# Attention heads in pairs in a hybrid attention and RWKV-7 layer on eight NeuronCores

## The chip, the cores and the metric

One Trainium2 chip runs the kernel on all 8 of its cores, one program on each. The time is the device time of the slowest core, in microseconds (us). Every core holds the whole sequence up to its own 64 tokens and computes those 64 tokens of the output, so no core waits for another; they share only the memory.

## What is computed

One post-norm layer over 16 meta tokens and 512 tokens of width 1024. One input projection feeds two head groups: sparse attention (8 heads of 64, the best 132 of 528 keys for every query, chosen by an indexer) and RWKV-7 time mixing (8 heads of 64, a state that is carried from chunk to chunk of 64 tokens). Their outputs go through one output projection, a layer norm, a gated convolution FFN of width 2816 and another layer norm. Everything is fp32. The part of the reference that the change touches is the attention over the chosen keys:

```python
logits = jnp.einsum('bqhd,bqkhd->bqhk', q_b, k_sel) * scale
logits = logits - slopes * dist
logits = jnp.where(sel_ok, logits, -jnp.inf)
p = jax.nn.softmax(logits, axis=-1)
return jnp.einsum('bqhk,bqkhd->bqhd', p.astype(v_sel.dtype), v_sel)
```

The kernel doesn't gather keys. It computes logits against all 528 keys and adds a very large negative number to those that were not chosen. A core has 66 queries: its 64 tokens and the 2 before them, which the convolution needs.

## The kernel before, in words

All engines run lists of steps that one table, `MIXERS`, puts in order. A step is a pair such as `("S", 3)`, and each engine has a function for the kinds of step in which it takes part. Within an engine, instructions run in the order of this table, and semaphores join the engines.

The table is written by `mixers()` (from L190). Its end interleaves two lists with `merged()`: the RWKV steps of four chunk pairs, and the rounds of the key selection followed by attention. `merged()` takes from the list whose share of its own total weight is behind; a round (`top`) weighs 1.3, a step of attention 1.2, and the products of RWKV 1.5 to 3 each.

The steps of one head `h` of attention are:

- `S`: TensorE multiplies queries by keys into a PSUM slot (`logits`, L1940): a product of 512 columns and one of 16. VectorE adds the distance and selection term from `SC` into `Lb` and takes the maximum of each row (`logits`, L1404).
- `E`: ScalarE writes the exponentials to `Pb` and their row sums to `rsum` (`exponentials`, L1062).
- `V`: VectorE inverts the sum and writes a diagonal matrix `diag` of 66 by 66 with it (`inverse_sum`, L1419).
- `T`: TensorE multiplies the exponentials by the diagonal matrix, which normalises and transposes them in five products (`transposes`, L1944); ScalarE copies the result to `PT` in three pieces (`transposed`, L1071).
- `O`: TensorE multiplies the values `vtok` by `PT` in five accumulating products (`values`, L1952); ScalarE copies the result into `att_in` (`attended`, L1082).

`Lb`, `Pb`, `PT` and `diag` have two buffers, for even and odd heads. The even head of a pair has its queries and keys in partitions 0 to 63, the odd one in 64 to 127.

The steps of the RWKV half that lie around these, for chunk pair `p`: `tk` (16 transposes of 128x128 into `TOK`, in two jobs), `ka` (products `KT,Aa`), `u0`, `nu`, `u` (products `TOK,N` in tiles of 32 rows that solve a triangular system by blocks), `kx` (`TOK,KA`), `qg`, `hy` (`TOK`), and `zy` for each chunk `c`, which carries the state: TensorE multiplies `Z` by `GT` and VectorE makes the next `Z` (`state`, L1468). Pair 4, the last, also makes the output rows, through `MR` and `QB`, so its products are more.

Every job of TensorE has one of four PSUM slots, by its place in the order of jobs modulo 4. `begin(job)` makes TensorE wait until the job four places earlier was evacuated. TensorE, ScalarE and VectorE all run strictly in the order of the table.

`run_in` (L1606) issues products of constants whose result is never read. Six stand ahead of `zy` of chunk 2, twelve ahead of the first `u0` of pair 1, and two ahead of each product of pair 4.

Behind the table come `ym` (a mean over the RWKV output), `mix` (the output projection: it starts with the rows of attention, `att_in`), a layer norm and the FFN. Their weights are loaded by SyncE, in pieces that are released by steps of the table.

## Time and profile before

| | us |
|---|---|
| median of 3 runs | 394.79 |
| lowest and highest run | 393.08 and 399.25 |
| profiled execution, device time | 391.03 |
| span of its slowest core, 7 | 389.3 |
| spans of the 8 cores | 379.1 to 389.3 |
| TensorE busy in the span | 326.1 (84%) |
| VectorE busy | 208.8 (54%) |
| ScalarE busy | 126.1 (32%) |

The profile follows core 7, the slowest. Times in it count from the first instruction of the core, so 1.7 us of the 391.03 lie outside the span. PE is TensorE's matrix products, PEld its weight loads, DVE VectorE, ACT ScalarE. PEclk is the granted clock of TensorE as a share of 2.4 GHz: 1.00 is 2.4 GHz, 0.50 is 1.2 GHz. A busy share of PE counts every instant in which some product was in the array, however small its tile.

### The profile page before, as it was taken

How to read it: one execution, taken by the hardware profiler on the slowest of the kernel's cores; microseconds unless marked ns; L12 is line 12 of the kernel's file. 1: busy time of each engine (PE TensorE's matmuls, PEld its weight loads, DVE VectorE, ACT ScalarE, POOL GpSimd, SP SyncE). 2: the span in 40 equal slices, each digit the busy share in tenths (PEclk: the TensorE clock that was granted, in tenths of full speed). 3: DMA queues.
4: the chain of work that ended last, by engine and by line, in shares of the span. 5: the costliest groups of instructions: out<-in, count | busy, mean ns of one | idle time of the engine just before them, and what ended most of it. 6: DMA issues, size and time to landing. Idle time of an engine off the chain costs nothing.

```text
span 389.3 us, 7671 instructions; the slowest of 8 cores (379.1 to 389.3 us)
## 1 busy us (share of the span) xinstructions
PE 326.1 (84%) x3186; PEld 229.4 (59%) x3186; DVE 208.8 (54%) x368; ACT 126.1 (32%) x233; POOL 81.9 (21%) x150
## 2 busy tenths in 40 slices
PE   0148999997889998999259799997988899999991
PEld 0138999883279884867257588886835333344330
DVE  2899521389982289398989865452133204040303
ACT  1565255693052435443111446342300001211100
POOL 5779522005301088860000000000000100000001
PEclk9999999998989998699755599999589899999997
DMA  7952833001951400790597000699607979999001
GB/s 193 261 136 59 221 93 95 2 0 46 240 122 29 112 26 15 227 314 4 125 264 195 0 3 3 195 301 341 249 2 223 330 233 316 303 341 355 6 0 27
DMA packets 41238, 58.47 MB, mean 150 GB/s; under 512 B 13518, under 2 KB 27619, under 8 KB 41205
## 3 DMA queue, kind: packets, MB, share of 16 engines
q1 hardware_dynamic: 40565, 56.29, 48.3%
q10 hardware_dynamic: 640, 1.71, 1.8%
q8 instruction: 25, 0.41, 0.5%
q14 instruction: 8, 0.07, 0.1%
HBM read 56.13 MB, written 1.33 MB: 148 GB/s over the span
## 4 chain that ended last, share of the span: by engine, by line
PE 42%; issue 24%; DVE 21%; DMA 4%; POOL 3%; ACT 3%; POOLq 0%; DVEq 0%; SPq 0%
PE slot L1612 32%; PE slot L1733 3%; DVE SC L1307 3%; DMA xin<-x_rows 3%; DVE m L1304 3%; PE slot L1695 2%; DVE Xi L1400 2%; DVE ptmp L1398 2%; POOL h_tok L752 2%; PE slot L1820 2%; DMA w_raw<-w_in 2%; PE slot L1608 2%; DVE csig L1315 1%; POOL mv L741 1%; DVE TOK L1428 1%
## 5 line engine op out<-in xcount | busy, mean ns | idle before, releaser
L1612 PE MATMUL slot<-hT_hi,w_hi 128*128 128x264 f32 x176 | 52.5, 298 | 0.0
L1612 PE MATMUL slot<-hT_lo,w_hi 128*128 128x264 f32 x176 | 51.5, 293 | 0.0
L1612 PE MATMUL slot<-hT_hi,w_lo 128*128 128x264 f32 x176 | 51.5, 292 | 0.0
L872 POOL TENSOR_TENSOR row_rstd<-row_var,mhalf 128x2 f32<-128x2 f32 (+1 forms) x2 | 2.1, 1066 | 208.8 <-DVE row_var L1540 208.8
L1612 PEld LDWEIGHTS slot<-hT_hi,w_hi 128*128 128x128 f32 x176 | 34.7, 197 | 0.8 <-ACT csig L935 0.4
L1612 PEld LDWEIGHTS slot<-hT_lo,w_hi 128*128 128x128 f32 x176 | 34.8, 198 | 0.0
L1612 PEld LDWEIGHTS slot<-hT_hi,w_lo 128*128 128x128 f32 x176 | 34.7, 197 | 0.0
L1612 PE MATMUL slot<-TOK,N 32*32 32x64 f32 x352 | 20.4, 266 | 10.8 <-DMA N<-blocks_out 6.4
L1645 PE MATMUL slot<-ident,h_tok 128*128 128x128 f32 (+1 forms) x32 | 7.2, 406 | 25.2 <-POOL h_tok L752 25.2
L1612 PEld LDWEIGHTS slot<-TOK,N 32*32 32x32 f32 x352 | 17.2, 139 | 12.3 <-DMA N<-blocks_out 6.6
L500 DVE TENSOR_TENSOR w_lo<-w_raw,w_hi 128x1024 fp32r<-128x1024 f32 x9 | 13.3, 1480 | 17.7 <-ACT w_hi L897 17.6
L1645 PEld LDWEIGHTS slot<-ident,h_tok 128*128 128x128 f32 (+1 forms) x32 | 5.8, 224 | 26.2 <-issue 17.3
L1572 DVE TENSOR_TENSOR tap_terms<-gbuf,parT 128x512 f32<-128x512 f32 (+1 forms) x6 | 3.6, 644 | 32.8 <-ACT gbuf L1153 32.8
L1092 ACT ACTIVATE TOK<-slot 32x512 f32<-32x512 f32 x15 | 8.8, 589 | 34.1 <-PE slot L1612 34.0
L1608 PE MATMUL slot<-mask,ident 128*128 128x128 f32 x104 | 15.4, 299 | 3.0 <-DVE Z L1481 2.4
L1733 PE MATMUL slot<-w_raw,h_win 128*68 128x512 f32 (+1 forms) x32 | 14.3, 596 | 3.5 <-DVE Aa L1323 2.0
L967 ACT ACTIVATE praw<-slot,parT 128x528 f32<-128x528 f32 x9 | 6.3, 702 | 33.4 <-PE slot L1612 33.4
L897 ACT ACTIVATE w_hi<-w_raw 128x1024 fp32r<-128x1024 f32 x11 | 11.6, 1052 | 15.9 <-DMA w_raw<-w_in 15.9
L1608 PEld LDWEIGHTS slot<-mask,ident 128*128 128x128 f32 x104 | 13.8, 207 | 4.0 <-DVE Z L1481 2.5
L815 POOL TENSOR_TENSOR Aa<-Aa,Pp 128x576 f32<-128x576 f32 x4 | 7.3, 1813 | 27.6 <-ACT Pp L1051 19.4
L1526 DVE SCALAR_TENSOR_TENSOR hx<-hx,slot 128x768 f32<-128x768 f32 (+1 forms) x2 | 1.6, 822 | 20.4 <-PE slot L1695 14.6
L1304 DVE MAX8 m<-SC 66x8 f32<-66x528 f32 x17 | 12.0, 706 | 0.5
(361 smaller groups left out, 742.3 us busy)
## 6 DMA issues: line engine op xcount, KB each, us to landing
w_raw<-w_in SPq DMA_DIRECT2D x11, 512.0 KB, 6.3
raw_keys<-w_ffn_up SPq DMA_DIRECT2D x9, 512.0 KB, 9.1
raw_keys<-w_ffn_down SPq DMA_DIRECT2D x7, 512.0 KB, 10.9
raw_parts<-w_ffn_up SPq DMA_DIRECT2D x6, 384.0 KB, 11.8
w_raw<-w_in SPq DMA_DIRECT2D x8, 256.0 KB, 2.9
w_raw<-w_out SPq DMA_DIRECT2D x4, 512.0 KB, 7.1
raw_parts<-w_out SPq DMA_DIRECT2D x4, 512.0 KB, 11.7
raw_pair<-w_ffn_up SPq DMA_DIRECT2D x4, 512.0 KB, 15.9
```

The lines of the kernel that those rows point to most:

```text
L500: eng.tensor_tensor(lo, raw_weights(u), hi, ALU.subtract).then_inc(s("low_pool" if u in POOL_UNITS else "low"), 1)
L752: pool.tensor_tensor(v, v, xin[0:ROWS[i], i, :], ALU.add).then_inc(s("normed"), 1)
L897: A(weight_parts(u)[0], raw_weights(u), ACT.Copy).then_inc(s("high"), 1)
L1092: last = A(of_all(rows, p, 1), by_head(job, rows), ACT.Copy)
L1304: then(V.max(best[:, 0, :], sc))
L1307: then(V.match_replace(sc, best[:, int(taken < 8), :], sc, TAKEN))
L1398: then(V.tensor_tensor(new, N3[:, j + 1:BLK, j:j + 1].to_broadcast([r, w, c]), X3[:, j:j + 1, 0:c].to_broadcast([r, w, c]), ALU.mult))
L1400: last = V.tensor_tensor(X3[:, j + 1:BLK, 0:c], X3[:, j + 1:BLK, 0:c], new, ALU.add)
L1608: pe.matmul(slot(job)[:, 0:P], ident[:, :], mask[:, :], start=True, stop=True)
L1612: last = pe.matmul(dst, a, b, start=n == 0, stop=n == len(pairs) - 1)
L1645: last = pe.transpose(slot(job)[:, P * k:P * k + r], token_rows(i)[:, P * k:P * (k + 1)], ident[0:r, 0:r])
L1733: last = pe.matmul(slot(job)[0:WB, cols], h_win[:, k, :], w[:, cols], start=k == 0, stop=k == KT_D - 1)
```

## The change

Attention runs by pairs of heads `j` = 0 to 3 (`NJ` is 4):

- `S` of an even head now issues the products of both heads, in turn: 512 columns of one, 512 of the other, 16 and 16. It begins by waiting for the slot of the odd head; the step of the odd head issues nothing on TensorE.
- `V` works on a pair: one reciprocal of two sums and two multiplications of `Pb` in place, 66x528 each. `diag` is gone.
- `T` works on a pair: ten transposes against the identity into one slot, five to each of its banks. ScalarE copies both heads with the same three instructions.
- `O` works on a pair: the products of the two heads in turn, into the two halves of the partitions of one slot, and one copy to `att_in`.
- In the table attention has 28 steps in place of 40, in the order S, V, T, O, E with another stagger, and there are 149 jobs in place of 157. `merged()` works with the new total, so the selection rounds and attention stand elsewhere among the RWKV steps.

```diff
@@ attention()
-    for n in range(HEADS + 3):
-        for kind, h in (("S", n), ("V", n - 1), ("T", n - 2), ("O", n - 3), ("E", n)):
-            if 0 <= h < HEADS:
-                steps.append((kind, h))
+    for n in range(NJ + 2):
+        for kind, j in (("S", n), ("V", n - 1), ("T", n - 1), ("O", n - 2), ("E", n)):
+            if 0 <= j < NJ:
+                steps += [(kind, 2 * j), (kind, 2 * j + 1)] if kind in ("S", "E") else [(kind, j)]
@@ exponentials(h), ScalarE
-                    product(act, f"T_{h - 2}")
+                    product(act, f"T_{h // 2 - 1}")
@@ transposed, ScalarE
-                v = slot(job)[:, 0:TILES * WIN].rearrange("p (t q) -> p t q", t=TILES)
-                A(PT[0:ROWS[0], h % 2, 0, :], v[0:ROWS[0], 0], ACT.Copy)
-                A(PT[:, h % 2, 1:LAST, :], v[:, 1:LAST], ACT.Copy)
-                empties(A(PT[0:WIN, h % 2, LAST, :], v[0:WIN, LAST], ACT.Copy), job)
+                v = banks(job, TILES * WIN).rearrange("p b (t q) -> p b t q", t=TILES)
+                A(PT[0:ROWS[0], :, 0, :], v[0:ROWS[0], :, 0], ACT.Copy)
+                A(PT[:, :, 1:LAST, :], v[:, :, 1:LAST], ACT.Copy)
+                empties(A(PT[0:WIN, :, LAST, :], v[0:WIN, :, LAST], ACT.Copy), job)
@@ inverse_sum(h) becomes shares(j), VectorE
-                then(V.reciprocal(rinv[0:WIN, h:h + 1], rsum[0:WIN, h:h + 1]))
-                if h >= 2:
-                    product(dve, f"T_{h - 2}")
-                V.tensor_scalar(diag[0:WIN, h % 2, :], ident[0:WIN, 0:WIN], rinv[0:WIN, h:h + 1], None, ALU.mult).then_inc(s("rinv"), 1)
+                dve.wait_ge(s("exp"), 2 * j + 2)
+                both = slice(2 * j, 2 * j + 2)
+                then(V.reciprocal(rinv[0:WIN, both], rsum[0:WIN, both]))
+                for b in range(2):
+                    last = V.tensor_scalar(Pb[0:WIN, b, :], Pb[0:WIN, b, :], rinv[0:WIN, 2 * j + b:2 * j + b + 1], None, ALU.mult)
+                last.then_inc(s("shares"), 1)
@@ logits, transposes, values, TensorE
-                hr = head_rows(h)
-                end_job(wide(slot(job)[0:WIN, :], qT[hr, h // 2, :], kT[hr, h // 2, :], T), job)
+                if h % 2:
+                    return
+                pair = [(f"S_{h + b}", head_rows(h + b)) for b in range(2)]
+                begin(pair[1][0])
+                for lo, hi in ((0, 512), (512, T)):
+                    for name, hr in pair:
+                        last = mm(slot(name)[0:WIN, lo:hi], [(qT[hr, h // 2, :], kT[hr, h // 2, lo:hi])])
+                        if hi == T:
+                            end_job(last, name)
-                    last = mm(slot(job)[0:ROWS[t], WIN * t:WIN * (t + 1)], [(Pb[0:WIN, h % 2, TCOLS[t]], d)])
+                pe.wait_ge(s("shares"), j + 1)
+                for b in range(2):
+                    for t in range(TILES):
+                        lo = 512 * b + WIN * t
+                        last = pe.transpose(slot(job)[0:ROWS[t], lo:lo + WIN], Pb[0:WIN, b, TCOLS[t]], ident[0:WIN, 0:WIN])
-                terms = [(vtok[0:ROWS[t], t, cols], PT[0:ROWS[t], h % 2, t, :]) for t in range(TILES)]
-                end_job(mm(slot(job)[head_rows(h), 0:WIN], terms), job)
+                for t in range(TILES):
+                    for b in range(2):
+                        cols = slice(HD * (2 * j + b), HD * (2 * j + b + 1))
+                        last = pe.matmul(slot(job)[head_rows(b), 0:WIN], vtok[0:ROWS[t], t, cols], PT[0:ROWS[t], b, t, :],
+                                         start=t == 0, stop=t == LAST)
```

How the order moves is best seen in three places. The first is on TensorE where the selection of keys ends. Before, from `zy` of chunk 1 on (`kT,qT` are logits, `TOK,N` is `u` of pair 2, `mask,ident` the run-in of `zy` 2, `ident,Aa` the first transpose of `tk` 3):

```order
L1612 MATMUL slot<-Z,GT 64x64 x8
L1612 MATMUL slot<-kT,qT 66x512
L1612 MATMUL slot<-kT,qT 66x16
L1612 MATMUL slot<-TOK,N 32x64 x16
L1612 MATMUL slot<-kT,qT 66x512
L1612 MATMUL slot<-kT,qT 66x16
L1608 MATMUL slot<-mask,ident 128x128 x6
L1612 MATMUL slot<-Z,GT 64x64 x8
L1820 MATMUL slot<-ident,Aa 128x128
```

The same place in the changed kernel:

```order
L1612 MATMUL slot<-Z,GT 64x64 x8
L1612 MATMUL slot<-TOK,N 32x64 x16
L1608 MATMUL slot<-mask,ident 128x128 x6
L1612 MATMUL slot<-Z,GT 64x64 x8
L1612 MATMUL slot<-kT,qT 66x512 x2
L1612 MATMUL slot<-kT,qT 66x16 x2
L1820 MATMUL slot<-ident,Aa 128x128
```

The first logits moved behind `u` 2, the run-in and `zy` 2. Job `S_1` now has the slot that `zy_2` had, and both logits wait for it.

The second place is on TensorE around the first transposed shares. Before, from `ka` of pair 3 (`diag,Pb` is `T`):

```order
L1612 MATMUL slot<-KT,Aa 64x64 x16
L1612 MATMUL slot<-TOK,KA 64x64 x16
L1612 MATMUL slot<-diag,Pb 78x66
L1612 MATMUL slot<-diag,Pb 128x66 x3
L1612 MATMUL slot<-diag,Pb 66x66
L1612 MATMUL slot<-TOK,N 32x64 x16
L1612 MATMUL slot<-TOK 64x64 x16
L1612 MATMUL slot<-kT,qT 66x512
L1612 MATMUL slot<-kT,qT 66x16
L1612 MATMUL slot<-TOK,N 32x64 x16
```

In the changed kernel, from the logits of heads 2 and 3 to the start of `zy` 3 and `u` 3 (`ident,Pb` is `T`):

```order
L1612 MATMUL slot<-kT,qT 66x512 x2
L1612 MATMUL slot<-kT,qT 66x16 x2
L1612 MATMUL slot<-TOK,N 32x64 x16
L1612 MATMUL slot<-TOK 64x64 x16
L1958 MATMUL slot<-ident,Pb 78x66
L1958 MATMUL slot<-ident,Pb 128x66 x3
L1958 MATMUL slot<-ident,Pb 66x66
L1958 MATMUL slot<-ident,Pb 78x66
L1958 MATMUL slot<-ident,Pb 128x66 x3
L1958 MATMUL slot<-ident,Pb 66x66
L1612 MATMUL slot<-Z,GT 64x64 x8
L1612 MATMUL slot<-TOK,N 32x64 x16
```

`T` of the first pair moved behind the logits of heads 2 and 3, `nu` 3 and `hy` 2, and stands directly ahead of `zy` 3.

The third place is on VectorE, whose shares these transposes wait for. Before, from the logits of head 3 (`Lb`, `nmax`; `diag` is `V`; `Z` is `zy`; `TOK` of 32 rows is `nu`):

```order
L1415 SCALAR_TENSOR_TENSOR Lb<-SC,slot 66x528
L1417 TENSOR_REDUCE nmax<-Lb 66x1
L1421 RECIPROCAL rinv<-rsum 66x1
L1424 TENSOR_SCALAR diag<-ident,rinv 66x66
L1428 TENSOR_TENSOR TOK<-TOK,slot 32x4x128 x2
L1481 TENSOR_TENSOR Z<-slot,wad 128x256
```

In the changed kernel, from the logits of head 2:

```order
L1414 SCALAR_TENSOR_TENSOR Lb<-SC,slot 66x528
L1416 TENSOR_REDUCE nmax<-Lb 66x1
L1428 TENSOR_TENSOR TOK<-TOK,slot 32x4x128 x2
L1414 SCALAR_TENSOR_TENSOR Lb<-SC,slot 66x528
L1416 TENSOR_REDUCE nmax<-Lb 66x1
L1421 RECIPROCAL rinv<-rsum 66x2
L1423 TENSOR_SCALAR Pb<-Pb,rinv 66x528 x2
L1481 TENSOR_TENSOR Z<-slot,wad 128x256
```

The first `V` of a pair moved behind the logits of the next pair and `nu` 3, and is the last thing ahead of `zy` 3.

## Rows read from the trace of the kernel before

**Rows 1.** The page: busy time, and the granted clock in 40 slices

```profile
PE 326.1 (84%) x3186; PEld 229.4 (59%) x3186; DVE 208.8 (54%) x368; ACT 126.1 (32%) x233; POOL 81.9 (21%) x150
PEclk9999999998989998699755599999589899999997
```

**Rows 2.** Busy time by stretch: us, busy of each engine, PEclk, DMA share, GB/s

```profile
191.00:217.00 26.00, 20.26 (x312) 16.20 (x312) 24.12 (x48) 6.00 (x10) 0.00 (x0) 0.50 0.73 187
217.00:220.00 3.00, 0.59 (x3) 0.49 (x3) 2.84 (x7) 0.60 (x1) 0.00 (x0) 0.50 0.00 0
220.00:224.00 4.00, 4.00 (x32) 3.66 (x32) 2.93 (x5) 1.66 (x4) 0.00 (x0) 0.52 0.02 4
224.00:256.00 32.00, 31.77 (x645) 26.72 (x644) 17.57 (x40) 15.92 (x41) 0.00 (x0) 1.00 0.29 88
256.00:270.00 14.00, 12.48 (x253) 11.02 (x252) 5.92 (x16) 3.68 (x14) 0.00 (x0) 1.00 0.99 308
270.00:285.00 15.00, 13.93 (x105) 9.84 (x107) 1.78 (x5) 3.78 (x12) 0.00 (x0) 0.55 0.62 233
```

**Rows 3.** Timeline of DVE: start, us, what, idle before

```profile
204.23 0.69 DVE L1428 TENSOR_TENSOR TOK<-TOK,slot 128x512 f32<-128x512 f32 x1 [0.85 <-PE slot L1612]
204.84 0.70 DVE L1304 MAX8 m<-SC 66x8 f32<-66x528 f32 x1
...
217.82 0.43 DVE L1309 TENSOR_SCALAR SC<-SC 66x528 f32<-66x528 f32 x1
218.29 0.70 DVE L1310 TENSOR_TENSOR SC<-SC,dist 66x528 f32<-66x528 f32 x1
219.03 0.43 DVE L1481 TENSOR_TENSOR Z<-slot,wad 128x256 f32<-128x256 f32 x1
219.49 0.42 DVE L1485 TENSOR_TENSOR Z<-Z,PL 128x256 f32<-128x256 f32 x1
219.83 0.69 DVE L1415 SCALAR_TENSOR_TENSOR Lb<-SC,slot 66x528 f32<-66x528 f32 x1
```

**Rows 4.** Timeline of PE at the lower clock and its rise

```profile
202.15 1.97 PE L1612 MATMUL slot<-TOK,KA 64*64 64x64 f32 x32 [1.32 <-issue]
...
213.15 1.91 PE L1612 MATMUL slot<-TOK,N 32*32 32x64 f32 x32
214.99 2.11 PE L1612 MATMUL slot<-kT,qT 64*66 64x512 f32 x4
219.51 2.93 PE L1608 MATMUL slot<-mask,ident 128*128 128x128 f32 x12 [2.41 <-DVE Z L1481]
```

**Rows 5.** Timeline of PE at the full clock

```profile
225.49 1.15 PE L1612 MATMUL slot<-kT,qT 64*66 64x512 f32 x4
226.57 0.69 PE L1612 MATMUL slot<-KT,Aa 64*64 64x64 f32 x32
227.09 1.11 PE L1612 MATMUL slot<-TOK,KA 64*64 64x64 f32 x32
228.13 1.14 PE L1612 MATMUL slot<-diag,Pb 66*78 66x66 f32 x10
229.20 1.08 PE L1612 MATMUL slot<-TOK,N 32*32 32x64 f32 x32
...
234.63 0.80 PE L1612 MATMUL slot<-PT,vtok 78*64 78x66 f32 x10
235.36 0.68 PE L1612 MATMUL slot<-Z,GT 64*64 64x64 f32 x16
```

**Rows 6.** Timeline of PE from `kx` of pair 4 to the end of the mixing

```profile
261.60 0.27 PE L1612 MATMUL slot<-TOK,KA 64*64 64x64 f32 x1
...
271.07 0.27 PE L1612 MATMUL slot<-TOK 64*64 64x64 f32 x1 [1.79 <-issue]
...
274.21 2.04 PE L1612 MATMUL slot<-diag,Pb 66*78 66x66 f32 x10
...
277.46 1.12 PE L1612 MATMUL slot<-QB,Z 64*64 64x64 f32 x16
...
280.98 5.77 PE L1695 MATMUL slot<-w_raw,att_in 128*64 128x512 f32 x16
```

**Rows 7.** Timeline of PE in the FFN: two products side by side

```profile
325.62 3.65 PE L1695 MATMUL slot<-raw_pair,own_T 128*64 128x512 f32 x16
```

More of the change, by code:

```diff
@@ L1065, in exponentials, with transposed, attended @@
                 if h >= 2:
-                    product(act, f"T_{h - 2}")
+                    product(act, f"T_{h // 2 - 1}")
                 A(Pb[0:WIN, h % 2, :], Lb[0:WIN, h % 2, :], ACT.Exp, bias=nmax[0:WIN, h:h + 1],
                   accum_out=rsum[0:WIN, h:h + 1]).then_inc(s("exp"), 1)
-            def transposed(h):
-                job = f"T_{h}"
+            def transposed(j):
+                job = f"T_{j}"
                 product(act, job)
-                if h >= 2:
-                    product(act, f"O_{h - 2}")
-                v = slot(job)[:, 0:TILES * WIN].rearrange("p (t q) -> p t q", t=TILES)
-                A(PT[0:ROWS[0], h % 2, 0, :], v[0:ROWS[0], 0], ACT.Copy)
-                A(PT[:, h % 2, 1:LAST, :], v[:, 1:LAST], ACT.Copy)
-                empties(A(PT[0:WIN, h % 2, LAST, :], v[0:WIN, LAST], ACT.Copy), job)
-            def attended(h):
-                evacuate(f"O_{h}", att_in[head_rows(h), h // 2, :], slot(f"O_{h}")[head_rows(h), 0:WIN])
+                if j:
+                    product(act, f"O_{j - 1}")
+                v = banks(job, TILES * WIN).rearrange("p b (t q) -> p b t q", t=TILES)
+                A(PT[0:ROWS[0], :, 0, :], v[0:ROWS[0], :, 0], ACT.Copy)
+                A(PT[:, :, 1:LAST, :], v[:, :, 1:LAST], ACT.Copy)
+                empties(A(PT[0:WIN, :, LAST, :], v[0:WIN, :, LAST], ACT.Copy), job)
+            def attended(j):
+                evacuate(f"O_{j}", att_in[:, j, :], slot(f"O_{j}")[:, 0:WIN])
             def solved(job, p, lo):
@@ L1493, in _ @@
                     "top": select_keys, "scan": scan, "ss": inverse_norms, "ft": features, "rd": decayed_queries, "bo": bonus, "ba": from_b,
-                    "ka": from_k, "br": from_r, "invb": begin_inverses, "inv": invert, "S": logits, "V": inverse_sum, "nu": first_blocks,
+                    "ka": from_k, "br": from_r, "invb": begin_inverses, "inv": invert, "S": logits, "V": shares, "nu": first_blocks,
                     "kx": through_later, "qg": through_chunk, "zy": state}
@@ L1940, in logits, with transposes, values @@
             def logits(job, h):
[L1941 to L1947 removed]
+                if h % 2:
[7 more added lines that the diff above has]
+                            end_job(last, name)
+            def transposes(job, j):
+                pe.wait_ge(s("shares"), j + 1)
[3 more added lines that the diff above has]
+                        last = pe.transpose(slot(job)[0:ROWS[t], lo:lo + WIN], Pb[0:WIN, b, TCOLS[t]], ident[0:WIN, 0:WIN])
+                end_job(last, job)
+            def values(job, j):
+                evacuated(pe, f"T_{j}")
                 for t in range(TILES):
[L1949 removed]
+                    for b in range(2):
+                        cols = slice(HD * (2 * j + b), HD * (2 * j + b + 1))
+                        last = pe.matmul(slot(job)[head_rows(b), 0:WIN], vtok[0:ROWS[t], t, cols], PT[0:ROWS[t], b, t, :],
+                                         start=t == 0, stop=t == LAST)
                 end_job(last, job)
[L1952 to L1956 removed]
             mine = {"p": projection, "pw": window, "pwT": window_transposes, "ssq": query_squares, "sskv": value_squares, "kmean": key_means, "kvar": key_variances,
```

14 lines of the change are left out of this document (2 added, 12 removed).

## Prediction

> **What bounds the kernel now.** I read the busy line and the clock line of the page first, then the chain that ended last, then the stretches by window, then the timelines of TensorE and VectorE. [Rows 1] show TensorE busy for 84% and, in the clock line, a dip to 5 in the middle and another about two thirds in. [Rows 2] place them. From 191 to 217 us VectorE is the bound: 24.12 of 26 us, rounds of the key selection, while TensorE runs small RWKV products at 0.50 of its clock. From 224 to 256 TensorE is busy 31.77 of 32 us at clock 1.00 and is the bound: whatever it no longer does there is time. From 256 to 270 it still fills 12.48 of 14 at 1.00. From 270 to 285 it fills 13.93 of 15 at 0.55. Behind that come the output projection and the FFN, again TensorE nearly without a gap, which the change doesn't touch; I carry them over unchanged. So the question is when `mix` starts, at 280.98 before [rows 6], and at what clock TensorE gets there.
>
> **How the clock behaves here.** TensorE ran at 1.2 GHz from 191 on although it was almost always busy from 204 to 217, and it ran logits twice there (the second at 214.99). It came back to 2.4 GHz only at the end of the window 220 to 224, behind the six products of run-in, 2.93 us from 219.51 on [rows 2, 4]. It then stayed at 2.4 GHz for 46 us of small products without one idle stretch of a microsecond. It went to 1.2 GHz behind the 1.79 us of standstill inside `hy` of pair 4 [rows 6], and full work on small products from 271 to 281 didn't bring it back; the first dense product, `mix`, did. A product costs nearly twice as much at the lower clock: `u` and the like 1.91 against 1.08, logits 2.11 against 1.15 [rows 4, 5].
>
> **The change part by part, work of TensorE.** Priced at the full clock, by start to start in [rows 5]:
> Logits: a head takes 1.08 (225.49 to 226.57), eight 8.6. In turn, the two heads of a pair use different rows of the array. No row shows this for rows of 64 and 512 columns. From one side, 16 products 64x64 in four quadrants take 0.52 (226.57 to 227.09), 33 ns each, where a 64-column product alone would need an eighth of a head's 0.86 for 512, 107 ns: three at a time. And two products side by side in columns take 3.65 for 16 records of 512 [rows 7], 228 ns, against about 430 alone: 1.9 at a time. From the other side, they may not overlap at all. I take 1.15 a pair: saves 4.0; the other end is 0.
> Transposes: a head takes 1.07 in ten records (each product is two passes). A transpose against the identity is one record, so a pair has ten where it had twenty. I take 1.1 a pair: saves 4.2; if weight loads set the pace as they are, this is firm to 0.5.
> Values: 0.73 a head (234.63 to 235.36). Two halves of the columns side by side go 1.9 at a time [rows 7]: 0.75 a pair, saves 2.8; the other end is 0.
> Together 11.0 us of TensorE work at the full clock.
> VectorE: a reciprocal and a 66x66 multiplication, 0.4 a head, become a reciprocal and two 66x528 multiplications of 0.43 [rows 3], about 1.05 a pair: 0.25 us more per pair, hidden, but the wait of each `T` is 0.65 longer. ScalarE has 12 copies fewer for `PT` and 4 fewer for `att_in`, some 1 us less in all, and idles half the time: nothing.
>
> **What moves.** Four waits come of the new order, and they cost more than the work.
> First, the selection. `merged()` puts two rounds between `nu` 1 and `kx` 1 where three were. `kx` 1 was already waited for, 0.85 [rows 3], and TensorE makes it no sooner, so one round (1.54 by the rows) falls behind the wait: the selection ends 1.54 later. `zy` 1 (0.80) now stands ahead of its end too. SC is ready at 221.35 in place of 219.0.
> Second, the first logits. Before, they ran at 211 and 215, under the selection. Now both wait for the slot of `zy` 2, which VectorE empties behind the selection, at 221.8. TensorE has `u` 2 (1.9), the run-in (2.9) and `zy` 2 (1.1) from 211.5 to 217.4 and then stands still for 4.4 us. The run-in, which before was followed by 46 us of work, is now followed by that standstill. I take the clock at 221.8 as 1.2 GHz.
> Third, `T` of the first pair. VectorE does logits of head 2 (1.35), `nu` 3 (1.4), logits of head 3 (1.35), `V` (1.05): 5.15 us behind the logits of that pair, while TensorE has only `nu` 3 and `hy` 2.
> Fourth, the same at the third pair: logits 2.7, `zy` 5 0.85, `V` 1.05 against `zy` 5 and `u` 4 on TensorE.
>
> **The sum, as a walk along TensorE.** From 221.8 at 1.2 GHz: logits 2.1, `tk` 3 3.5 (twice 1.75 for its 16 transposes), `ka` 1.0, `kx` 1.95 [rows 4], `u0` 1.9, `qg` 1.1: 233.4. Logits 2.1: 235.5. VectorE's 5.15 more: `T` can start at 240.7 (TensorE is free at 238.5). `T` 2.1, `zy` 3 1.1, `u` 3 1.9, `zy` 4 1.1, logits 2.1: 249.0. Here, with dense logits of two heads and 16 full transposes in a row, I let the clock rise, in the middle of `tk` 4 (2.9): 251.9. Before, `tk` 4 ended at 242.3: 9.6 behind.
> Then at 2.4 GHz: `ka` 0.5, `kx` 1.05, `T` 1.1, `u0` 2.1, `O` 0.75, `qg` 0.6, `nu` 2.1, `hy` 0.65, logits 1.15: 261.9; `zy` 5 and `u` 4 2.6: 264.5. VectorE is ready with `V` at 261.9 + 2.7 + 0.85 + 1.05 = 266.5: 2.0 of standstill, about what the clock fell behind in [rows 6]. `T` 1.1: 267.6. From here at 1.2 GHz: `zy` 6 and `O` 2.6; `kx`, `qg` and `hy` of pair 4, which took 6.35 without the standstill and the products between (from 261.60, [rows 6]), by 1.8: 11.4; `T` 2.1, and the rest at the pace that it had at this clock between 274 and 281 (`zy` 7 1.8, `O` 1.35, `zy` 8 1.05 and so on, 1.12 for 16 products of 64x64, [rows 6]), 6.7: 290.4. `mix` starts 9.4 later than at 280.98. The profiled execution's 391.03 becomes 400.4; the median of the runs shown lies 3.8 above it, so 404.
>
> **The rivals.**
> A. The clock stays at 1.2 GHz all the way, since nothing as dense as the run-in stands in it. The 12.6 us from 251.9 to 264.5 become 23, the wait at the third pair goes: some 8.5 more, +18, 413. For it: [rows 2], full work from 204 to 217 and from 271 to 281 that didn't raise it. Against: a pair of logits in turn fills twice the array. A page points the same way: the Trainium skill, "TensorE: Matmul & The Clock Gate", Part 4, says that transposes don't count as busy for the clock as products do. By that rule the 32 transposes of `tk` and the 40 of `T`, which were products, would not help it up, and this rival would be the likelier. This trace shows no stretch of transposes alone long enough to decide; the sum above doesn't use it.
> B. The clock is up again directly behind the first logits and behind each stall. Then `T` of the first pair starts at about 237, `tk` 4 ends near 248 after a fall and a rise, and `mix` starts 1 to 6 later: +3, 398. For it: the run-in brought it up within 4.4 us. Against: that was the densest thing there is.
> C. The clock holds, and the change does what its edits say: the waits are short for it. From 221.8 at 2.4 GHz TensorE reaches `T` at 236.3 (ScalarE's two copies, table load 1.28, two exponentials 1.7 and `u0` hold the logits until 230), ends `tk` 4 at 242.6, level with before, and then the 11 us pay: `T` of the third pair at 257.3, `hy` done at 266 to 268, the tail at full clock 4.75: `mix` at 271 to 273, some 9 earlier, 386. For it: 46 us of small products kept 2.4 GHz [rows 2]. Against: it needs both stalls of 3.5 and 2 us not to matter, where 1.79 did.
> D. The logits don't overlap: 1.0 more per pair at the full clock, 2.1 at the lower, so +4 to +6 on any of these. It is inside the ranges.
>
> **How the numbers follow.** The forecast, 404 (+9.4), gets 0.38; its own range is 400 to 409. A gets 0.20, B 0.25, C 0.17. 2% is 7.9 us, about what a measurement of this kernel tells from no change. Slower by over 2%: A and three quarters of the forecast, 0.49. Within 2%: B nearly whole, a quarter of the forecast, a little of C, 0.34. Faster: C, 0.17. The range from 387 to 415 leaves out the better half of C and the worse part of A with D.
>
> **What would show it.** Right: in the windows of the changed kernel PEclk near 0.5 for much of 222 to 250; TensorE idle some 4 us ahead of the first logits, released by VectorE's `Z`, and 2 to 4 us ahead of the first `ident,Pb`; a pair of logits in about 1.2 us, `T` in 1.1 and `O` in 0.75 at the full clock; `mix` near 290. Wrong: PEclk 1.0 from 222 to 265 (C), no wait ahead of `T`, or pairs of logits of 2.2 us at the full clock (D). If `mix` starts late with a clock near 1.0, my walk has a wait wrong; if early, the clock.

## The result and the profile after

| | before | changed |
|---|---|---|
| median of 13 runs, us | 394.49 | 397.91 |
| lowest and highest, us | 389.49 and 400.71 | 395.89 and 400.78 |
| profiled execution, us | 391.03 | 396.37 |
| spans of the 8 cores in it, us | 379.1 to 389.3 | 387.6 to 394.6 |

The ratio to before is 1.010, with an interval of 1.007 to 1.014: slower by 3 to 5 us. The forecast was 404, slower by 9. All ratios, and the times of the experiments, are those of undisturbed executions; in others the clock of some cores rises only to 0.81 for a part of the time, and cores that show this in the stretch measured below are left out of its mean.

The page of the changed kernel, slowest core 2, busy time and granted clock in 40 slices:

```profile
PE 322.6 (82%) x3146; PEld 228.9 (58%) x3146; DVE 209.7 (53%) x364; ACT 123.3 (31%) x217; POOL 82.5 (21%) x150
PEclk9999999999989996998555767865579899999997
```

Against [rows 1] TensorE is busy 3.5 us less, though by the forecast it does 11 us less work at full speed, and between its dips the clock line has no row of 9s. The windows of the changed kernel, core 2 (us, busy of PE, PEld, DVE, ACT, POOL, PEclk, DMA share, GB/s), say where:

```profile
191.00:217.00 26.00, 18.66 (x300) 16.72 (x299) 22.63 (x47) 4.12 (x7) 0.00 (x0) 0.50 0.66 162
217.00:220.00 3.00, 1.88 (x8) 0.74 (x8) 1.36 (x3) 0.00 (x0) 0.00 (x0) 0.50 0.00 0
220.00:224.00 4.00, 4.00 (x72) 3.80 (x70) 2.96 (x5) 1.83 (x2) 0.00 (x0) 0.74 0.02 4
224.00:232.00 8.00, 5.92 (x138) 4.66 (x137) 3.44 (x6) 4.12 (x8) 0.00 (x0) 0.81 0.01 2
232.00:240.00 8.00, 5.03 (x92) 4.41 (x86) 4.36 (x9) 2.14 (x6) 0.00 (x0) 0.50 0.01 2
240.00:248.00 8.00, 7.49 (x118) 5.83 (x118) 5.72 (x11) 3.94 (x6) 0.00 (x0) 0.84 0.16 44
248.00:256.00 8.00, 6.26 (x150) 5.79 (x149) 0.69 (x1) 3.73 (x11) 0.00 (x0) 0.80 1.02 355
256.00:270.00 14.00, 12.05 (x182) 9.77 (x181) 6.72 (x14) 3.79 (x11) 0.00 (x0) 0.62 0.99 316
270.00:281.00 11.00, 11.00 (x175) 10.33 (x176) 3.24 (x9) 1.14 (x5) 0.00 (x0) 0.50 0.33 109
```

In [rows 2] TensorE was busy 31.77 of 32 us at clock 1.00 between 224 and 256. Now it is busy 24.7, at 0.50 to 0.84, and from 270 on it is full at half the clock. The timeline of PE in the changed kernel, core 2, has the standstills, in brackets with what ended them:

```profile
210.48 2.93 PE L1608 MATMUL slot<-mask,ident 128*128 128x128 f32 x12
213.34 1.12 PE L1612 MATMUL slot<-Z,GT 64*64 64x64 f32 x16
218.12 2.11 PE L1612 MATMUL slot<-kT,qT 64*66 64x512 f32 x8 [3.66 <-DVE Z L1481]
...
221.71 0.42 PE L1820 MATMUL slot<-ident,VY 128*128 128x128 f32 x1
...
222.24 0.27 PE L1820 MATMUL slot<-ident,KT 128*128 128x128 f32 x1
...
228.33 1.56 PE L1612 MATMUL slot<-kT,qT 64*66 64x512 f32 x8 [2.08 <-ACT TOK L1091]
...
235.77 1.29 PE L1958 MATMUL slot<-ident,Pb 66*78 66x66 f32 x10 [2.97 <-DVE Pb L1423]
...
249.54 0.81 PE L1966 MATMUL slot<-PT,vtok 78*64 78x66 f32 x20
...
252.71 1.09 PE L1608 MATMUL slot<-mask,ident 128*128 128x128 f32 x4 [1.74 <-ACT MR L1093]
...
264.30 1.29 PE L1958 MATMUL slot<-ident,Pb 66*78 66x66 f32 x10 [1.95 <-DVE Pb L1423]
...
286.46 5.58 PE L1695 MATMUL slot<-w_raw,att_in 128*64 128x512 f32 x16
```

Before had two of over 1 us between 217 and `mix`, 2.41 ahead of the run-in and 1.79 in `hy` [rows 4, 6]. Now there are five, and each is followed by a fall of the clock or keeps it low. Between the first two the clock came up, inside the 16 transposes of `tk` 3: one takes 0.42 at 221.71 and 0.27 at 222.24. On five of the eight cores the run-in had raised it once already, and it fell again in the first standstill. VectorE, same core, ahead of the first transposed shares and in the selection:

```profile
200.41 0.69 DVE L1428 TENSOR_TENSOR TOK<-TOK,slot 128x512 f32<-128x512 f32 x1 [2.38 <-PE slot L1612]
...
229.86 0.70 DVE L1414 SCALAR_TENSOR_TENSOR Lb<-SC,slot 66x528 f32<-66x528 f32 x1 [2.85 <-PE slot L1612]
230.59 0.70 DVE L1416 TENSOR_REDUCE nmax<-Lb 66x1 f32<-66x528 f32 x1
231.79 1.38 DVE L1428 TENSOR_TENSOR TOK<-TOK,slot 32x512 f32<-32x512 f32 x2 [0.49 <-PE slot L1612]
233.19 0.70 DVE L1414 SCALAR_TENSOR_TENSOR Lb<-SC,slot 66x528 f32<-66x528 f32 x1
233.93 0.70 DVE L1416 TENSOR_REDUCE nmax<-Lb 66x1 f32<-66x528 f32 x1
234.55 0.15 DVE L1421 RECIPROCAL rinv<-rsum 66x2 f32<-66x2 f32 x1
234.73 0.89 DVE L1423 TENSOR_SCALAR Pb<-Pb,rinv 66x528 f32<-66x528 f32 x2
```

ScalarE had ended the exponentials of the pair at 226.97; VectorE comes to their shares at 234.55. In the selection the wait for `kx` 1 grew from 0.85 [rows 3] to 2.38.

To compare kernels, the span is cut at three points of each core: the first MAX8 of the selection, its end (the last write of `SC`), and the first product of `mix`. Means over the 8 cores of a profiled execution, in us:

| | first MAX8 | selection | its end to `mix` | `mix` to the end |
|---|---|---|---|---|
| before | 184.1 | 32.4 | 61.0 | 107.5 |
| changed | 182.5 | 34.8 | 68.5 | 106.0 |

### The profile page after: what moved, and what is told of

It is laid out like the page before. It is cut to its first block, busy times and chain, and to the rows that moved or that the text cites. A ratio compares the mean times of both kernels' runs of the same rounds, so it can differ in the third digit from the quotient of the medians.

```text
span 394.6 us, 7559 instructions; the slowest of 8 cores (387.6 to 394.6 us)
## 1 busy us (share of the span) xinstructions
PE 322.6 (82%) x3146; PEld 228.9 (58%) x3146; DVE 209.7 (53%) x364; ACT 123.3 (31%) x217; POOL 82.5 (21%) x150
## 4 chain that ended last, share of the span: by engine, by line
PE 37%; issue 25%; DVE 21%; ACT 7%; DMA 5%; POOL 3%; SPq 0%; POOLq 0%; DVEq 0%; ACTq 0%
PE slot L1612 27%; DVE SC L1306 3%; DVE m L1303 3%; DMA real_col<-real 3%; DMA w_raw<-w_in 3%; PE slot L1695 2%; DVE Xi L1399 2%; DVE ptmp L1397 2%; POOL h_tok L751 2%; PE slot L1608 1%; PE slot L1733 1%; DVE TOK L1428 1%; PE slot L1966 1%; PE slot L1958 1%; PE slot L1820 1%
## 5 line engine op out<-in xcount | busy, mean ns | idle before, releaser
L1612 PEld LDWEIGHTS slot<-hT_lo,w_hi 128*128 128x128 f32 x176 | 34.7, 197 | 0.0
L1612 PE MATMUL slot<-TOK,N 32*32 32x64 f32 x352 | 23.2, 287 | 11.0 <-DMA N<-blocks_out 7.0
L1612 PEld LDWEIGHTS slot<-TOK,N 32*32 32x32 f32 x352 | 19.2, 152 | 12.8 <-DMA N<-blocks_out 7.2
L499 DVE TENSOR_TENSOR w_lo<-w_raw,w_hi 128x1024 fp32r<-128x1024 f32 x9 | 12.4, 1385 | 17.1 <-ACT w_hi L896 17.0
L1608 PE MATMUL slot<-mask,ident 128*128 128x128 f32 x104 | 17.6, 325 | 1.7 <-ACT MR L1093 1.7
L1608 PEld LDWEIGHTS slot<-mask,ident 128*128 128x128 f32 x104 | 15.3, 226 | 3.0 <-issue 2.6
L1428 DVE TENSOR_TENSOR TOK<-TOK,slot 32x512 f32<-32x512 f32 (+2 forms) x12 | 8.2, 680 | 13.0 <-PE slot L1612 12.9
L1733 PE MATMUL slot<-w_raw,h_win 128*68 128x512 f32 (+1 forms) x32 | 12.7, 544 | 2.5 <-DVE Aa L1322 2.1
L881 ACT ACTIVATE TOK<-slot 128x1024 f32<-128x1024 f32 (+1 forms) x10 | 9.9, 1020 | 14.7 <-PE slot L1820 14.7
```

The lines of the kernel that those rows point to most:

```text
L499: eng.tensor_tensor(lo, raw_weights(u), hi, ALU.subtract).then_inc(s("low_pool" if u in POOL_UNITS else "low"), 1)
L881: empties(A(dst, src, func, **kw), job)
L1428: return V.tensor_tensor(of_all(rows, p, q), of_all(rows, p, q), by_head(job, rows), ALU.add)
L1608: pe.matmul(slot(job)[:, 0:P], ident[:, :], mask[:, :], start=True, stop=True)
L1612: last = pe.matmul(dst, a, b, start=n == 0, stop=n == len(pairs) - 1)
L1733: last = pe.matmul(slot(job)[0:WB, cols], h_win[:, k, :], w[:, cols], start=k == 0, stop=k == KT_D - 1)
```

## The experiments

They ran on four chips, each beside runs of the kernel before on the same one, which took 389.7 to 392.1 us there. Where two kernels ran on different chips, their ratios to before are compared. "The stretch" is from the end of the selection to `mix`, read off the timelines of each profiled execution: mean of 8 cores (where it says so, of fewer) and, in brackets, lowest and highest. It was 61.0 (58.7 to 62.0) in before's first profile and 68.5 (67.8 to 69.1) in the changed kernel's.

| kernel | stretch, us | ratio to before | interval |
|---|---|---|---|
| before_again | 61.4 (56.4 to 63.8) | 0.996 | 0.986 to 1.005 |
| after_again | 67.8 (66.8 to 68.3), six cores | 1.018 | 1.012 to 1.023 |
| after_late | 67.5 (61.0 to 69.0) | 1.028 | 1.020 to 1.037 |
| one_by_one | 68.3 (67.8 to 69.0) | 397.7 us beside 389.7 | 1 run of 2 |
| filled | 57.7 (55.5 to 60.9) | 383.6 us beside 389.9 | 1 run of 7 |
| v_ahead | 59.4 (55.2 to 62.8) | 1.004 | 0.998 to 1.010 |
| s_ahead | 60.6 (56.8 to 65.6) | 1.008 | 1.003 to 1.013 |
| shares_alone | 60.0 (55.6 to 65.5) | 0.995 | 0.989 to 1.000 |
| old_places | 58.4 (51.8 to 60.8), six cores | 0.993 | 0.988 to 0.997 |
| tuned | 57.9 (53.2 to 61.5) | 0.989 | 0.983 to 0.994 |
| before_late | 55.1 (54.1 to 56.3) | 0.981 | 0.973 to 0.989 |
| tuned2 | 54.0 (50.9 to 58.3) | 0.983 | 0.974 to 0.991 |
| tuned2_late | 44.6 (44.0 to 45.5) | 0.951 | 0.945 to 0.958 |

**before_again: the kernel before, no edit.**

> The kernel before, unchanged, for a second profile and the spans of its cores in many executions. From the first MAX8 of the selection to the first product of mix the profiled execution took 94.4 us on core 7 and 93.4 in the mean of the cores; in the changed kernel it took 103.6 on core 2 and 103.2 in the mean, 9.2 to 9.8 more, while the medians differ by 3.4 only. Theory 1, the profile of before was a lucky one in this stretch (the clock fell only once): the second profile shows 96 us or more on some cores and a lower clock than 0.913. Theory 2, the stretch is always 93 to 94 and the missing 5 us lie ahead of the selection or behind mix, where the cores of one execution differ by 7 us: the second profile shows 93 to 94 again and other starts of the selection than 180 to 187.

From the first MAX8 to `mix` it took 93.8 us in the mean (32.4 of selection and 61.4), as in the first profile (93.4), and its clock was 0.908 to 0.925. Theory 2 holds for the mean: that first profile was not lucky there. But cores differ, 88.8 to 96.2, and one is over the 96 of theory 1. The first MAX8 came at 177.3 to 184.6, a spread of 7 us among cores that had run the same instructions.

**after_again: the changed kernel, no edit.**

> The changed kernel, unchanged, timed beside before on the chip of the last four runs, where before took 389.9 us (median of its undisturbed executions) with 382.4 in the mean of the cores. Theory 1, the stretch from the first MAX8 to mix costs 9 to 10 us more on every core, everywhere, and the 1.0% of the first chip is small because before's slowest core was late there for another reason: mean of the cores 391 to 392, time 396 to 398, ratio 1.015 to 1.022. Rival, something ahead of the selection or behind mix gives back some 5 us each time: mean of the cores 387, ratio 1.008 to 1.013.

It came to run on another chip than the expectation says, where before took 389.7 us. Ratio 1.018; the time was 396.1 us, and the mean of the cores 389.2 beside 382.7. The ratio is theory 1's, the mean lies between the two (6.5 us more, 9 expected). On this chip the change costs 1.2 to 2.3%, on the first 0.7 to 1.4%.

**filled: products of constants in the waits.**

```diff
+                run_in(pair[0][0], {0: 10, 2: 6}.get(h, 0))
                 begin(pair[1][0])
@@ transposes
+                run_in(job, {0: 12, 1: 2, 2: 8}.get(j, 0))
                 pe.wait_ge(s("shares"), j + 1)
```

> The changed kernel with products of constants in its waits: 10 ahead of the logits of heads 0 and 1, 6 ahead of those of heads 2 and 3, 12, 2 and 8 ahead of the transposes of pairs 0, 1 and 2. The waits themselves stay as long as their reasons last. Theory 1, the clock is most of what the new order costs: PEclk 0.95 or more from 220 to 262 (0.50 to 0.84 in the changed kernel), mix 4 to 7 us earlier than in the changed kernel, ratio to before 0.992 to 1.000. Rival, the waits cost by themselves, since VectorE and ScalarE, which have no such clock, hold the chain: the clock rises, and the time stays within 1 us of the changed kernel's or above it, ratio 1.008 to 1.015.

The windows of core 2:

```profile
224.00:232.00 8.00, 7.54 (x164) 6.44 (x159) 4.52 (x7) 3.99 (x8) 0.00 (x0) 1.00 0.02 4
232.00:240.00 8.00, 7.10 (x109) 5.86 (x107) 5.18 (x12) 4.24 (x10) 0.00 (x0) 1.00 0.00 0
240.00:248.00 8.00, 6.29 (x184) 5.81 (x182) 3.88 (x8) 3.41 (x9) 0.00 (x0) 1.00 0.70 221
248.00:256.00 8.00, 7.97 (x112) 6.35 (x112) 3.30 (x6) 2.17 (x6) 0.00 (x0) 0.57 1.02 332
256.00:270.00 14.00, 12.16 (x268) 11.12 (x266) 6.66 (x18) 3.60 (x11) 0.00 (x0) 0.99 0.90 288
```

On this core the clock holds at 1.00 from 224 to 248 and falls at the one wait that had no filling, 1.74 us ahead of `nu` 4; on three other cores it also fell for 3 us at 237. The stretch is 10.7 us shorter, on every core by 6.9 or more, with more work in it and with TensorE's waits filled, not taken away. That is more than the 4 to 7 us expected, and more than the change lost in the stretch (7.5). So the low clock is what most of the new order's cost consists of. (The time is of one run, so it has no interval; the stretch is of eight cores.)

**v_ahead and s_ahead: one move each in the table.**

```diff
-        for kind, j in (("S", n), ("V", n - 1), ("T", n - 1), ...
+        for kind, j in (("V", n - 1), ("S", n), ("T", n - 1), ...
```

> The changed kernel with one change of order: V of a pair ahead of the logits of the next pair, in place of behind them. Theory 1, the 2.97 us of standstill ahead of the first transposes come of V's place: they fall below 0.5, those ahead of the third pair (1.3 to 2.0) too, and mix comes 3 to 5 us earlier than in the changed kernel: ratio to before 0.998 to 1.003; the two first waits (3.7 and 2.1) stay, and with them a clock of 0.5 for part of 228 to 242. Rival, the wait is only moved (the exponentials on ScalarE are what is late): 2 us or more of standstill remain ahead of the first transposes, ratio 1.008 or more.

Ahead of the first transposes there was no standstill left, nor ahead of the third. The stretch is 9.1 us shorter than in the changed kernel, for waits of 3.0 and 1.9 that went, though two of 0.6 to 0.9 came. In the time less of it shows: the ratio is 1.004 where after_again has 1.018, some 5.5 us. The waits of 4.5 and 2.1 us stayed.

```diff
-MIXERS = mixers()
+MIXERS = moved(mixers(), ([("S", 0), ("S", 1)], ("zy", 2)))
```

> The changed kernel with one change of order: the logits of heads 0 and 1 ahead of zy of chunk 2 and its run-in. Theory 1, what hurts at the first place is that the run-in is followed by a standstill: with the wait ahead of the run-in (2.4 us, as in before) PEclk is 1.00 from 221 to the next standstill of over 1 us, ahead of the logits of heads 2 and 3, and mix comes 1.5 to 3 us earlier than in the changed kernel. The waits ahead of the logits of heads 2 and 3 and of the first transposes grow by about what TensorE gains, since ScalarE and VectorE set them. Rival, the first place alone decides the clock for all that follows: PEclk stays 1.00 to 250, and mix comes 7 us or more earlier.

The stretch is 7.9 us shorter in the mean, but 56.8 on one core and 65.6 on another. Of the 4.5 us ahead of the first logits 1.1 to 2.9 came back in the middle of `tk` 3, as a wait for VectorE's `Lb`. The waits behind it stay, on most cores 0.8 to 1.2 and 3.7, and cores differ in whether the clock comes back between them. On core 0 it held to 231, on core 1 it was at 0.50 from 223 to 243. The time is 3.4 us less than after_again's, which ran beside it. The mean is the 7 us or more of the rival, but the clock didn't stay up to 250 on any core, so neither theory holds as a whole; what the two runs show is that taking away a standstill gives back more than its length, by the stretch, and an amount that varies from core to core.

**one_by_one: the logits of a pair not in turn.**

```diff
-                for lo, hi in ((0, 512), (512, T)):
-                    for name, hr in pair:
+                for name, hr in pair:
+                    for lo, hi in ((0, 512), (512, T)):
```

> The changed kernel with the logits of a pair one head behind the other (512 and 16 columns of the even head, then of the odd) in place of in turn. Theory 1, products in different halves of the rows run at the same time only if they are neighbours in the queue: a pair takes 4.1 to 4.2 us at 1.2 GHz in place of 2.11, and mix comes 4 to 6 us later. Rival, the turns gain nothing and what gains is something else: 2.1 us at 1.2 GHz again, mix within 1 us.

The rival holds. Core 6 of this kernel, both heads, one behind the other:

```profile
242.89 2.12 PE L1612 MATMUL slot<-kT,qT 64*66 64x512 f32 x8
```

and core 6 of before_again, one head alone, at 1.2 and at 2.4 GHz:

```profile
212.62 2.11 PE L1612 MATMUL slot<-kT,qT 64*66 64x512 f32 x4
223.49 1.15 PE L1612 MATMUL slot<-kT,qT 64*66 64x512 f32 x4
```

Two heads (8 records) take what one takes (4 records), in either order of issue. What pays is that the two heads are neighbours, in other halves of the rows; the turns add nothing.

**shares_alone: one edit of the change in before's order.**

```diff
-                if h >= 2:
-                    product(dve, f"T_{h - 2}")
-                V.tensor_scalar(diag[0:WIN, h % 2, :], ident[0:WIN, 0:WIN], rinv[0:WIN, h:h + 1], None, ALU.mult).then_inc(s("rinv"), 1)
+                V.tensor_scalar(Pb[0:WIN, h % 2, :], Pb[0:WIN, h % 2, :], rinv[0:WIN, h:h + 1], None, ALU.mult).then_inc(s("rinv"), 1)
@@ transposes
-                d = diag[0:WIN, h % 2, :]
-                    last = mm(slot(job)[...], [(Pb[0:WIN, h % 2, TCOLS[t]], d)])
+                    last = pe.transpose(slot(job)[...], Pb[0:WIN, h % 2, TCOLS[t]], ident[0:WIN, 0:WIN])
```

> The kernel before in its own order with one edit of the change: VectorE multiplies the exponentials of a head in place (66x528) and TensorE transposes them against the identity. Theory 1, a head's transposes take 0.5 to 0.6 us at 2.4 GHz in place of 1.14, 4 us less over eight, no new standstill, and since TensorE is the bound from 224 to 270, mix comes 3 to 4 us earlier after the end of the selection (57 to 58 in place of 61), unless the standstill put down to issue grows: ratio 0.989 to 0.996. Rival, the wait for VectorE, 0.6 longer per head, shows on TensorE: a standstill of 0.3 to 0.6 ahead of the transposes and a ratio of 0.998 to 1.003.

Core 1:

```profile
223.27 0.50 PE L1946 MATMUL slot<-ident,Pb 66*78 66x66 f32 x5
...
229.90 0.68 PE L1610 MATMUL slot<-Z,GT 64*64 64x64 f32 x16 [0.61 <-DVE TOK L1426]
```

0.50 a head in place of 1.14 [rows 5], so 5 us less work. A wait of 0.61 for VectorE ahead of `zy` 4 came on every core. The stretch is only 1 us shorter in the mean: 55.6 on core 1, which kept its clock to 262, 65.5 on core 7, which lost it at 245, behind a standstill of 0.85 put down to issue. So most of the saving goes to the clock, and with an interval that ends at 1.000 the rest is barely told from nothing.

**old_places: all edits, in the order of before.** Each step of a pair stands where the odd head's stood.

```diff
+def in_pairs(steps):
...
+            h = which[0]
+            if h % 2:
+                out += [(kind, h - 1), (kind, h)] if kind in ("S", "E") else [(kind, h // 2)]
...
-MIXERS = mixers()
+MIXERS = in_pairs(mixers())
```

> The changed kernel's instructions in the order of before: the table is written with before's 40 steps, and each step of a pair stands where that of the odd head stood (so the values' shares stand ahead of the next logits, and the first logits ahead of the run-in). Theory 1, what costs is the new order with its waits and the clock that falls behind them, the edits themselves pay: no standstill over 1.5 us between the run-in and hy of pair 4, PEclk 1.00 from 224 to 256, selection in 32.4 to 33.2 us, and mix 5 to 9 us earlier than in before: ratio 0.977 to 0.987. Rival, the edits themselves cost (the exponentials of two heads behind each other, longer waits for the multiplied exponentials on VectorE): waits ahead of the transposes of 1 us or more remain and the clock falls: ratio 1.00 to 1.01.

0.993, better than both kernels but not 0.977 to 0.987. Behind the run-in no wait for another engine over 1.5 us is left; 1.40 ahead of `u` 3 (VectorE did two heads' logits ahead of `nu` 3) and 0.83 ahead of `nu` 4 are left, and the clock fell behind each (core 4): 0.89 from 224 to 240, 0.73 to 256, then 0.50 to `mix`. The pairing itself makes a lump of 2.8 us on VectorE, the logits of two heads from 228.77 on, and `nu` 3 had to wait for it.

**tuned and tuned2: two and five moves more.**

```diff
 tuned:
+([("T", 0), ("nu", 3)], ("S", 2)), ([("T", 1)], ("E", 4))
 tuned2:
+([("T", 0), ("nu", 3)], ("hy", 2)), ([("S", 2), ("S", 3)], ("u", 3)), ([("E", 2), ("E", 3)], ("zy", 4)),
+([("T", 1)], ("E", 4)), ([("V", 1)], ("tk", 4, 0))
```

> The order of old_places with two moves: T 0 and nu 3 ahead of the logits of heads 2 and 3, and T 1 behind qg 3. They aim at the two standstills that old_places showed before its clock fell, 1.40 us ahead of u 3 (VectorE's nu 3 stood behind the logits of two heads) and 0.83 ahead of nu 4 (ScalarE's copies of T 1 stood ahead of those of u0 4). Theory 1, the clock falls only behind standstills, so with these gone it holds: no idle over 0.6 us from the run-in to hy 4, PEclk 1.00 from 224 to 262, from the end of the selection to mix 52 to 55 us (60.8 in old_places on its undisturbed cores, 61.0 in before), ratio to before 0.970 to 0.980. Rival, small products in this order don't hold the clock whatever the standstills: it falls again with no idle over 0.6 us ahead, 58 us or more, ratio 0.985 or above.

It missed: 0.989. The wait moved to `zy` 4 (1.88 us, all cores, released by VectorE's `Z`), and then came this, core 0:

```profile
248.75 0.22 PE L1634 MATMUL slot<-MR,N 32*32 32x64 f32 x3
252.86 0.26 PE L1634 MATMUL slot<-TOK,N 32*32 32x64 f32 x1 [3.88 <-issue]
```

A standstill in the middle of one job, put down to issue: no semaphore released it. [Rows 6] have one of 1.79 of the same kind. What these wait for is told in the last section.

> As tuned, with the logits of heads 2 and 3 behind zy 3, so that VectorE's two logits (2.8 us) stand no longer ahead of the carry of zy 3, for which zy 4 stood still 1.88 us in tuned. Theory 1, that standstill goes and PEclk is 1.00 from 221 to where the loads begin (about 238 to 245); the standstills put down to issue in nu 4 and u 4 (0.7 to 3.9 us in tuned) stay or grow, and the clock falls behind them: 55 to 58 us from the end of the selection to mix, ratio 0.980 to 0.990. Rival, another wait of 1 us takes its place before 240: ratio as tuned, 0.985 to 0.993.

No wait for another engine over 0.5 us is left behind the run-in. The standstills put down to issue are 0.4 to 3.2 us, one to three on every core, all between 241 and 266, while the loads run. 0.983, and a stretch of 54.0, a little below the 55 to 58 expected.

**before_late: the kernel before, its loads later.**

```diff
             evacuated(sp, "bo")
-            load_units(EARLY_RAW, RAW_KEYS)
             product(sp, "hy_2")
-            load_units(EARLY_RAW + RAW_KEYS, RAW_PAIR)
             product(sp, "hy_3")
-            load_units(EARLY_RAW + RAW_KEYS + RAW_PAIR, RAW_PAIR)
             product(sp, f"u_{OUT_PAIR}")
-            load_units(EARLY_RAW + RAW_KEYS + 2 * RAW_PAIR, RAW_BLOCKS)
             product(sp, f"hy_{OUT_PAIR}")
+            load_units(EARLY_RAW, RAW_KEYS + 2 * RAW_PAIR + RAW_BLOCKS)
```

> The kernel before with one change on SyncE: the 16 loads of FFN weights that steps of pair 3 and 4 release from about 244 us on (9, 2, 2 and 3 of 512 KB or less) wait for hy of pair 4. Theory 1, the standstills of TensorE put down to issue (1.79 in hy 4, 0.4 to 1.0 before it, all at a DMA share of 0.99) come of its instructions arriving late behind these loads: none over 0.3 us is left before mix, PEclk stays 1.00 from 224 to mix, the end of the selection to mix takes 54 to 56 us (61.0 in before), ratio 0.982 to 0.990 if the FFN doesn't wait for its weights. Rival, these standstills have another cause at the same place in the program: they stay, and with them the clock at 0.5 from 271 to 281, ratio 0.998 or more.

The windows of core 7, cut as in [rows 2]:

```profile
224.00:256.00 32.00, 31.90 (x623) 26.70 (x621) 16.99 (x36) 15.21 (x39) 0.00 (x0) 0.95 0.01 2
256.00:270.00 14.00, 14.00 (x293) 12.52 (x292) 5.92 (x16) 5.12 (x19) 0.00 (x0) 1.00 0.01 2
270.00:285.00 15.00, 12.87 (x144) 7.79 (x142) 5.86 (x13) 3.44 (x10) 0.00 (x0) 0.99 0.94 289
```

Not one standstill over 0.4 us between the run-in and `mix`, on any core, and the clock doesn't fall ahead of `mix` as it did. So the loads made these standstills, and the second dip came with them. A standstill isn't needed for every fall, though: on cores 1, 6 and 7 the clock went to 0.50 for some 3 us between 228 and 237 (the 0.95 above), and core 7's TensorE had been busy without a gap from 226 on. These three took 56.2 to 56.3 us, the other five 54.1 to 54.7. Ratio 0.981, from an edit that has nothing to do with attention.

**tuned2_late: tuned2 with the same edit.**

> tuned2 with the 16 loads held until hy 4, as in before_late. Theory 1, nothing over 0.6 us stands still from the run-in to mix, PEclk 1.00 all the way: 47 to 50 us from the end of the selection to mix, that is 5 to 7 less than before_late and 11 to 14 less than before, ratio 0.962 to 0.972: this is what the edits are worth when neither order nor loads stand against them. Rival, without the standstills small products in this order still don't hold the clock: it falls before mix, 52 us or more, ratio above 0.975.

Better than theory 1: 44.6 us and 0.951. The clock line of the page (slowest core 2), and the windows of that core:

```profile
PEclk9999999999898999789965558999999899999997
```

```profile
224.00:240.00 16.00, 15.52 (x378) 13.20 (x378) 10.69 (x21) 9.43 (x17) 0.00 (x0) 0.97 0.01 3
240.00:256.00 16.00, 15.91 (x383) 14.10 (x378) 10.93 (x21) 7.86 (x22) 0.00 (x0) 1.00 0.01 3
256.00:262.00 6.00, 5.51 (x169) 5.13 (x170) 3.62 (x12) 1.58 (x7) 0.00 (x0) 1.00 0.13 33
```

The second dip is gone. Beside before_late, 55.1, the edits with a fitting order are worth 10.4 us. This version beats both kernels; before by 4.2 to 5.5%.

**after_late: the changed kernel with the same edit.**

> The changed kernel with the 16 loads of FFN weights held until hy 4, as in before_late and with no other edit. Theory 1, its standstills (4.5, 2.1, 3.0, 1.7 and 1.5 us, all released by VectorE or ScalarE) have nothing to do with the loads and the low clock follows from them: the same five standstills stay, 66 to 69 us from the end of the selection to mix (68.5 in the changed kernel), ratio to before 1.008 to 1.020. Rival, the full queues cost the changed kernel too, through late instructions that hide in its waits or through slower copies: 64 us or less, ratio below 1.005, and then the 9 us of the change are not all of its order.

67.5 us, with the standstills in place; only on core 6 did the clock come back sooner (61.0). 1.028, where theory 1 had 1.008 to 1.020. Its loads weren't in its way: the loss is that of the order. Against tuned2_late, which has the same edits and the same loads and differs in the order alone, the stretch is 22.9 us longer; against before_late 12.4. The first comparison, 61.0 to 68.5, shows less because before lost 6 us to its loads and the changed kernel about 1.

## Why the prediction was right or wrong

**The selection** was forecast 2.35 us longer. It was 32.4 and is 34.7 on every core but one (35.0); the wait for `kx` 1 grew by the 1.5 that the forecast named.

**The walk along TensorE** from the end of the selection, forecast and core 2 of the changed kernel, in us:

| | forecast | measured |
|---|---|---|
| first logits | 0.4 | 0.6 |
| first transposes | 19.3 | 18.3 |
| end of `tk` 4 | 30.5 | 27.2 |
| third transposes | 45.1 | 46.8 |
| `mix` | 69.0 | 69.0 |

The sum is right and its parts are not; errors cancel. The forecast had the clock low from the start to `tk` 4, high to the third pair, low to `mix`. On core 2 it rose three times (at 222, 242 and 259) and fell three times (at 229, 253 and 263). It rose sooner after the first logits than I let it, as rival B said. But three waits are longer than in the walk or not in it: 2.08 ahead of the logits of heads 2 and 3 (ScalarE, which the walk for rival C names and the forecast's doesn't carry), 2.97 where it had 2.2, and 1.74 ahead of `nu` 4, which it doesn't have at all. They used up the time won, so that the right sum is luck. Of the clock rival B was the better account, of the length of the waits neither.

**Work of TensorE.** Logits 1.15 a pair, as forecast, in whichever order they are issued, so rival D falls (1.15 to 1.16 in tuned and tuned2_late, where the clock was up). Values 0.74 from start to start (0.81 as a row), forecast 0.75. Transposes 0.78 a pair at 2.4 GHz and 1.29 at 1.2, forecast 1.1 and 2.1: the records were halved, and each was cheaper as well. From start to start, as the forecast counts, a pair is 0.63 in tuned2_late, so transposes save 6.0 where it had 4.2, and all three together some 13, an estimate from these rows, where it had 11.0. tuned2_late against before_late gives 10.4 in the time of the stretch, with another order as well.

**Rival A**, the clock low all the way, didn't come: this kernel's clock returned in the middle of the 16 transposes of `tk` 3. In tuned2_late it held at 1.00 from 240 to 262 across the transposes of attention. The Trainium skill, "TensorE: Matmul & The Clock Gate", Part 4, holds that transposes don't count as busy for the clock; if they don't, the products between them were enough here. No run has transposes alone.

**Rival C**, the edits pay, is what the edits do in an order that suits them, 0.983 (tuned2) with the loads as they were and 0.951 with the loads held, and not what this change does.

**The step that failed** is the last one of the sum: "The profiled execution's 391.03 becomes 400.4; the median of the runs shown lies 3.8 above it, so 404." From the first MAX8 to `mix` the profiled cores took 94.4 and 103.7 us, 9.3 more where the forecast said 9.4. But the parts that "I carry over unchanged" didn't stay. The slowest core of before started its selection at 186.6, that of the changed kernel at 182.8, with the same instructions ahead; so the profiled executions differ by 5.3. And the medians differ by 3.4, as before's profiled execution was 3.5 below its median and the changed kernel's 1.5. The time is that of the slowest of 8 cores, and their starts lie 7 us apart. So the walk missed by 0.1, and the 6 us between the 9.4 forecast and the 3.4 measured are nearly all these two: 3.8 of the starts and 1.9 of the medians. To add the 3.8 between profiled execution and median as a constant had no reason behind it. Runs on two other chips gave 1.018 and 1.028 (after_late), with medians 6.4 and 7.9 apart, so the first chip's 1.010 is at the low end. It is before that differs there: the ten of its runs that count have a median of 394.0, and in the four later comparisons it took 389.7 to 392.1, while the changed kernel took 397.6 on the first and 396.1 on another. Why stays open: the cores of before in its single runs on the first chip aren't known. A part of the 9.3 is also missing from the mean of the cores (6.5 and 8.8 more); behind `mix` the cores take 105 to 108 us, half of the difference at its start, where the clock is still low on some, and the changed kernel's first profile had more of the 105s. That isn't shown to be its doing.

## What to carry to other kernels

- Where an engine's clock depends on what it did, price a wait by the work behind it, not by its length: waits of 5 us taken away gave back 9 in the stretch, though only some 5.5 of it in the time of the slowest core. Look for the first standstill, fill it or move it, and look again.
- Pairing two steps saves their work and makes lumps on the engines that follow. Merge the steps, then place the pair anew; a table that interleaves by weight won't see it.
- When the time is that of the slowest of several cores, a gain or loss in one stretch is safe by that stretch, and uncertain by the spread of the cores at its start.
